# A hybrid decoder layer on eight cores: when down products, transposes, residual passes, the convolution's normalisation and the output product take their turns

## The diff under test

- In a down group only the last two chunks wait for the last products (before: every group after the last product). The stage itself begins when chunk nb-3 is there.
- `turn` comes one quarter later in the first net, after the third quarter's group of the next tile; in the mixer's output it comes after both groups of the next tile; turn 8 after one more group of the second net.
- The last block of the second net uses 8 banks, not 6. VectorE ends tiles 1 to 7 alone, its two passes between the next tile's additions; ScalarE and GpSimd do 512 columns of tile 8 only.
- The attention pipeline advances only at projections and pairs (and once at `taps` 5,1), from one step further on.
- VectorE's twelve residual passes ahead of attention become eight; the other eight of the sixteen go beside the first eight gates. VectorE evacuates the query projections of the second half of the rows.
- The convolution's normalisation is in place in `acc`, no longer through two buffers. The two ScalarE copies of the late taps come among its silus.
- Output product: first (1..5, quarter 0) on the attention half; then, chunk by chunk as the silus end, the other half of the four held groups with the weights of one quarter.
- The nine loads of `r` are spread over the first chunks; the output weights' loads come later; row loads come earlier.

```diff
@@ mixer_pieces
-    out, it = [], -3
+    out, it = [], -2
     for x in p:
-        if it <= NB and (x[0] != "taps" or x[2] == 1):
+        if it <= NB and (x[0] != "taps" or x == ("taps", 5, 1)):
@@ down_group
                 for c in range(nb):
+                    if c >= nb - 2:
+                        PE.wait_ge(prod, (F.f, BLOCK0[fb] + c, len(F.groups) - 1))
                     i = e.matmul(bank[b][:, :], hT[F.f][:, c, col:col + 128], w[:, c, :], start=(c == 0), stop=(c == nb - 1))
@@ ffn
-                    j_end, g_end = todo[-1]
-                    PE.wait_ge(prod, (F.f, j_end, g_end))
+                    PE.wait_ge(prod, (F.f, BLOCK0[fb] + BLOCKS[fb] - 3, len(F.groups) - 1))
...
-                                down_group(F, fb, q, t, 6)
-                                if F.f == 1 and n > 0 and q == 1:
+                                down_group(F, fb, q, t, 6 if F.f == 1 else 8)
+                                if F.f == 1 and n > 0 and q == 2:
                                     turn(1, F.last_tiles[n - 1])
@@ TensorE, end of the mixer
+            PE.wait_ge(aT_ok, NB - 1)
+            out_part(1, 0, 0, 8, 0, True, False)
+            out_part(2, 0, 0, 8, 1, True, False)
+            out_part(3, 0, 0, 8, 6, True, False)
             taps(6, 1, 2)
-            PE.wait_ge(aT_ok, NB - 1)
-            held = [(1, 0, 0), (1, 1, 1), (2, 0, 6), (2, 1, 7), (3, 0, 2)]
-            for n, (t, q, b) in enumerate(held):
-                out_part(t, q, 0, 8, b, True, False)
-                if n == 3:
-                    taps(7, 1, 3)
+            out_part(4, 0, 0, 8, 7, True, False)
+            taps(7, 1, 3)
+            out_part(5, 0, 0, 8, 2, True, False)
             conv_sums(1)
-            PE.wait_ge(cs, (0, 7))
-            for (t, q, b) in held:
-                out_part(t, q, 8, 16, b, False, True)
+            for k in range(8, 16):
+                PE.wait_ge(cs, (0, k - 8))
+                w, landed = out_unit(0, k // 4)
+                PE.wait_ge(landed, ("out", k // 4))
+                for t, b in ((1, 0), (2, 1), (3, 6), (4, 7)):
+                    i = e.matmul(bank[b][:, :], M[:, k, (t - 1) * 128:t * 128], w[:, k % 4, :], start=False, stop=(k == 15))
...
@@ ScalarE
-            conv_silu(0)
+            conv_silu(0, range(0, 2))
             conv_out(7, 1)
+            conv_silu(0, range(2, 8))
             conv_stats(1)
-            conv_silu(1)
+            conv_silu(1, range(8))
@@ VectorE, ahead of attention
+            res_mean(1, 5, rowG, (row_in[0], ("g", 1)))
             affine(1, 0, xb, 0, C_LN1G, C_LN1B)
+            early = [5, 6, 7, 8]
+            for t in early[1:4]:
+                res_mean(1, t, rowG, (row_in[0], ("g", 1)))
+            ev_q(0)
+            ev_q(1)
...
-            early = [5, 6, 7, 8, 1, 2, 3, 4]
             for n, t in enumerate(early):
-                res_mean(1, t, rowG, (row_in[0], ("g", 1)))
+                res_root(1, t, rowB, (res_v, "row"))
...
-            for t in early[0:4]:
-                res_root(1, t, rowB, (res_v, "row"))
@@ VectorE, conv_norm
-                cn.by(e.tensor_tensor(t_t[c % 2][:], acc[:, c, cols], rstd_t[h], ALU.mult), (h, c, 0))
+                cn.by(e.tensor_tensor(part, part, rstd_t[h], ALU.mult), (h, c, 0))
                 DVE.wait_ge(cn, (h, c, 0))
-                cn.by(e.tensor_tensor(t_t[c % 2][:], t_t[c % 2][:], nmr_t[h], ALU.add), (h, c, 1))
+                cn.by(e.tensor_tensor(part, part, nmr_t[h], ALU.add), (h, c, 1))
@@ VectorE, pairs
                     gate(c, g, u)
+                    if u < 4:
+                        res_mean(1, 1 + u, rowG, (row_in[0], ("g", 1)))
+                    elif u < 8:
+                        res_root(1, u - 3, rowB, (res_v, "row"))
@@ VectorE, the end
+            for t in FFN2.last_tiles:
                 for q in range(4):
                     add_down(FFN2, 3, q, t)
+                    if t > 1 and q == 0:
+                        last_mean(t - 1, D)
+                    if t > 1 and q == 1:
+                        last_root(t - 1, D)
                 tile_stats(3, t, (down, (2, 3, 3, t)))
...
+            last_mean(8, YS)
+            last_root(8, YS)
@@ GpSimd, loads of the output weights
-                        for n in range(2, 6):
-                            load_out(n)
-                    if (c, g) == (6, 2):
-                        load(("out", 6)); load(("out", 7))
+                        load_out(2); load_out(3)
+            conv_square(6, 1)
+            POOL.wait_ge(h4_in[1], (7, 1))
+            load_out(4); load_out(5)
+            conv_square(7, 1)
+            load(("out", 6)); load(("out", 7))
@@ SyncE
             for i in range(9):
-                if i == 0:
-                    SP.wait_ge(mm, ("up", 1, 1, 2))
+                SP.wait_ge(mm, ("up", 1, 2 + i, 0))
                 r_in[i].by(e.dma_start(out=r[:, i, :], in_=xr_d[i * 128:(i + 1) * 128, :]), "x")
```

More of the change, by code:

```diff
@@ L26 @@
 HC = 1060
+YS = 1536
 C_LN1G, C_LN1B, C_LN2G, C_LN2B = 0, 16, 32, 48
@@ L184, in one_pass @@
         evq = sig("evq")
+        evd = sig("evd")
         evv = sig("evv")
@@ L228, in one_pass @@
         M = sb("M", [128, KC, TOWN], BF16, at["M"])
-        junk = sb("junk", [128, 512], BF16, at["M"] + 32768)
+        junk = {2: sb("junk", [128, 512], BF16, at["M"] + 32768), 1: sb("junk1", [128, 512], BF16, at["Y"] + 36864 + 46336)}
+        junk[3] = junk[2]
         wring = sb("wring", [128, 4, KC, 128], BF16, at["W"])
@@ L521, in conv_sums @@
                     give(4 + x, i, ("csum", h, x), (cst_v, (h, "nmr")))
+            attn_iter(-3)
             for piece, it in PIECES:
@@ L547, in out_part @@
                     last_use[("out", q, t)] = ("out", t, q)
+            PE.wait_ge(aT_ok, NB - 1)
+            out_part(1, 0, 0, 8, 0, True, False)
+            out_part(2, 0, 0, 8, 1, True, False)
+            out_part(3, 0, 0, 8, 6, True, False)
             taps(6, 1, 2)
-            PE.wait_ge(aT_ok, NB - 1)
-            held = [(1, 0, 0), (1, 1, 1), (2, 0, 6), (2, 1, 7), (3, 0, 2)]
-            for n, (t, q, b) in enumerate(held):
-                out_part(t, q, 0, 8, b, True, False)
-                if n == 3:
-                    taps(7, 1, 3)
-            conv_sums(1)
-            PE.wait_ge(cs, (0, 7))
-            for (t, q, b) in held:
-                out_part(t, q, 8, 16, b, False, True)
-            rest = [(3, 1), (4, 0), (4, 1)] + [(t, q) for t in range(5, 9) for q in range(2)]
+            out_part(4, 0, 0, 8, 7, True, False)
+            taps(7, 1, 3)
+            out_part(5, 0, 0, 8, 2, True, False)
+            conv_sums(1)
+            for k in range(8, 16):
[4 more added lines that the diff above has]
+                    i = e.matmul(bank[b][:, :], M[:, k, (t - 1) * 128:t * 128], w[:, k % 4, :], start=False, stop=(k == 15))
+                    if k == 15:
+                        give(b, i, ("out", t, 0), (outp, (t, 0)))
+            for n, t in enumerate(range(1, 5)):
+                out_part(t, 1, 0, 16, (3, 0, 1, 6)[n], True, True)
+            for k in range(8, 16):
+                PE.wait_ge(cs, (1, k - 8))
+                out_part(5, 0, k, k + 1, 2, False, k == 15)
+            rest = [(t, 0) for t in range(6, 9)] + [(t, 1) for t in range(5, 9)]
             for n, (t, q) in enumerate(rest):
-                if t == 5:
-                    PE.wait_ge(cs, (1, 7))
-                out_part(t, q, 0, 16, (3, 0, 1, 6, 7, 2, 4, 5)[n % 8], True, True)
+                out_part(t, q, 0, 16, (7, 3, 0, 1, 6, 2, 4)[n], True, True)
             for n, t in enumerate(range(1, 9)):
@@ L567, in pe_program @@
                     out_part(t, q, 0, 16, (2 * n + q - 2) % 6, True, True)
-                    if q == 2 and t > 1:
-                        turn(2, t - 1)
+                if t > 1:
+                    turn(2, t - 1)
             def ready2(g):
@@ L579, in first2 @@
                 ffn_group(FFN2, "gate", 0, 0)
+                ffn_group(FFN2, "up", 0, 0)
                 turn(2, 8)
-                ring["n"] = 1
-                for kind, j, g in (("up", 0, 0), ("gate", 1, 0), ("up", 1, 0)):
+                for kind, j, g in (("gate", 1, 0), ("up", 1, 0)):
                     ffn_group(FFN2, kind, j, g)
@@ L631, in last_block @@
                         tile_square(2 * F.f - 1, t, q, (down, (F.f, 3, q, t)))
-                        if F.f == 1 and n > 0 and q == 1:
+                        if F.f == 1 and n > 0 and q == 2:
                             affine(1, tiles[n - 1], xb, tiles[n - 1] * 128, C_LN1G, C_LN1B)
                     tile_root(2 * F.f - 1, t)
-                    if F.f == 2:
-                        ACT.wait_ge(small, (3, t, "nmr"))
-                        yn_a.by(e.activation(r[:, t, 1280:D], r[:, t, 1280:D], AF.Identity, bias=st[:, t, 13:14], scale=st[:, t, 12:13]), t)
+                if F.f == 2:
+                    ACT.wait_ge(small, (3, 8, "nmr"))
```

(130 more changed lines are left out.)

16 lines of the change are left out of this document (9 added, 7 removed).

## The computation

```python
def reference(x, ...):          # x (4, 2048, 2048) float32
    x = layer_norm(A * x + 0.5 * swiglu_ffn(x, w1_gate, w1_up, w1_down), ln1)    # D_FF 5632
    u = x @ w_in + b_in                                                        # 3328 columns
    q, k, v, conv_in = split(u)                        # 16 query heads, 2 key heads of 64
    attn = sliding_window_attention_with_sinks(q, k, v)       # window 128, blocks of 128
    a, g = split(conv_in)                                          # 1024 channels each
    h = depthwise_causal_conv(a * sigmoid(g), 31 taps) + b
    conv = silu(layer_norm(h))                                 # over the 1024 channels
    x = layer_norm(A * x + concat(attn, conv) @ w_out + b_out, ln2)
    return layer_norm(A * x + 0.5 * swiglu_ffn(x, w2_gate, w2_up, w2_down), ln3)
```

## The kernel as it stood

| | us |
|---|---|
| median of 3 runs | 2530.74 |
| lowest run | 2529.6 |
| the profiled execution's own time | 2527.07 |
| its span, slowest core (all: 2519.8 to 2526.0) | 2526.0 |
| TensorE busy | 2352.9 (93%) |
| VectorE busy | 702.1 (28%) |
| ScalarE busy | 429.7 (17%) |
| GpSimd busy | 217.9 (9%) |

### One profiled run, no edit

One profiled execution on the slowest core, in us unless ns is written; L12 is line 12 of the kernel. 1 busy time (PEld: TensorE's weight loads), 2 busy tenths in 40 slices (PEclk: granted clock), 3 DMA queues, 4 the chain that ended last, 5 costly groups with the idle time before them and its releaser, 6 DMA issues.

```text
span 2526.0 us, 33302 instructions; the slowest of 8 cores (2519.8 to 2526.0 us)
## 1 busy us (share of the span) xinstructions
PE 2352.9 (93%) x13114; PEld 1206.0 (48%) x13256; DVE 702.1 (28%) x1350; ACT 429.7 (17%) x1048; POOL 217.9 (9%) x325
## 2 busy tenths in 40 slices
PE   6999999999999999979888498999999999999995
PEld 3555456545654565444555244444444444444442
DVE  0001211121112111677563236342210220021036
ACT  0000000000000001527553226100000000000023
POOL 2000000000000000000122100000000001000014
PEclk9999999999999999999998799999999999999998
DMA  8962146314631364053435550674156307524622
GB/s 140 234 114 51 26 73 113 67 23 70 114 69 23 55 109 88 1 147 58 94 77 107 97 133 1 124 119 100 26 95 116 65 17 123 96 40 70 110 71 100
DMA packets 50984, 212.13 MB, mean 84 GB/s; under 512 B 5776, under 2 KB 8848, under 8 KB 42640
## 3 DMA queue, kind: packets, MB, share of 16 engines
q0 software_dynamic: 38448, 165.30, 38.5%
q1 hardware_dynamic: 12384, 44.70, 5.4%
HBM read 360.51 MB, written 14.75 MB: 149 GB/s over the span
## 4 chain that ended last, share of the span: by engine, by line
PE 82%; DMA 5%; DVE 5%; issue 3%; ACT 3%; POOL 1%; SPq 0%; DVEq 0%; ACTq 0%; POOLq 0%
PE ps L334 49%; PE ps L348 23%; PE ps L544 3%; PE ps L511 3%; DMA xb<-xT 1%; DMA H<-scr 1%; PE ps L416 1%; DMA scr<-hch 1%; ACT junk L614 1%; DMA wring<-w1u 1%; PE ps L502 1%; ACT e L665 1%; PE ps L359 1%; DMA wring<-w1g 1%; DVE stt L892 1%
## 5 line engine op out<-in xcount | busy, mean ns | idle before, releaser
L334 PE MATMUL ps<-xb,wring 128*128 128x384 bf16 x4096 | 669.5, 327 | 8.5 <-DMA wring<-w1g 5.8
L334 PE MATMUL ps<-M,wring 128*128 128x512 bf16 x2759 | 605.6, 379 | 3.0
L334 PEld LDWEIGHTS ps<-xb,wring 128*128 128x128 bf16 x4096 | 401.4, 98 | 276.4 <-issue 12.8
L348 PE MATMUL ps<-dring,hT 128*128 128x512 bf16 x2265 | 497.0, 379 | 9.5 <-DVE hT L771 7.2
L771 DVE TENSOR_TENSOR hT<-sil,ps 128x384 bf16<-128x384 f32 (+1 forms) x220 | 133.5, 608 | 1147.6 <-PE ps L334 1109.7
L334 PEld LDWEIGHTS ps<-M,wring 128*128 128x128 bf16 x2816 | 275.5, 98 | 332.0
L605 ACT ACTIVATE sil<-ps 128x384 f32<-128x384 f32 (+1 forms) x220 | 117.1, 533 | 1664.6 <-PE ps L334 1664.5
L348 PEld LDWEIGHTS ps<-dring,hT 128*128 128x128 bf16 x2312 | 225.8, 98 | 280.4 <-issue 9.0
L788 DVE SCALAR_TENSOR_TENSOR r<-ps,r 128x512 f32<-128x512 f32 x272 | 185.5, 689 | 392.1 <-PE ps L348 389.0
L348 PE MATMUL ps<-dlast,hT 128*128 128x512 bf16 x664 | 147.4, 379 | 9.1 <-DVE r L788 5.8
L511 PE MATMUL ps<-xb,wring 128*128 128x352 bf16 x768 | 125.2, 324 | 0.0
(11 more groups left out here) (120 smaller groups left out, 1095.8 us busy)
## 6 DMA issues: line engine op xcount, KB each, us to landing
wring<-w1g POOLq DMA_DIRECT2D x44, 512.0 KB, 6.5
wring<-w1u POOLq DMA_DIRECT2D x44, 512.0 KB, 7.2
wring<-w2g POOLq DMA_DIRECT2D x44, 512.0 KB, 6.6
wring<-w2u POOLq DMA_DIRECT2D x44, 512.0 KB, 6.8
wring<-win POOLq DMA_DIRECT2D x26, 512.0 KB, 6.2
dring<-w1d POOLq DMA_DIRECT2D x8, 1408.0 KB, 14.8
dring<-w2d POOLq DMA_DIRECT2D x8, 1408.0 KB, 15.7
r<-xr SPq DMA_DIRECT2D x9, 1024.0 KB, 36.6
```

Source lines behind the costliest of these rows:

```text
L334: i = e.matmul(bank[b][:, 0:n], w[:, k, :], xsrc[F.f][:, k, t0:t0 + n], start=(k == 0), stop=(k == KC - 1))
L348: i = e.matmul(bank[b][:, :], hT[F.f][:, c, col:col + 128], w[:, c, :], start=(c == 0), stop=(c == nb - 1))
```

## Timing with the edit

Faster: a run takes 2.3% less time than it did.

| | before | after |
|---|---|---|
| median | 2530.74 us | 2471.85 us |
| ratio of after to before, 95% interval | | 0.977 (0.9747 to 0.9794) |
| span of the profiled execution | 2526.0 | 2470.9 |
| all TensorE waits in the waits view, added | 142.7 | 92.0 |
| TensorE busy | 2352.9 | 2346.4 |

The account below looks back on a forecast made before the run. TensorE, busy 93% of the span, was taken to bound the kernel. Gains of 9 + 13 + 9 + 3 + 8 + 5 + 8 + 6 + 4 = 65 us, less 5 for new waits, led to 2471 us, range 2452 to 2496.

Parts of the forecast that it names:

- new waits: Mixer: residual pass beside each of eight gates, and later loading of the second quarter's four output weights, cost 5 us.
- shifted copies: Convolution taps: late attention steps and later output loads relieve 8 of 29.7 us; the write and read through memory stay.
- the channel sums: Convolution's sums: 11.5 us wait behind eight silus falls to some 3 by in-place norms and earlier tap copy; 8 us.
- 3 for scores: Attention scores: of their remaining waits for VectorE, beyond the one long wait, 3 us go.
- the clock: TensorE's clock, 0.74 in the stretch with most idle time: less idleness gives back perhaps 6 us.
- The down stages' wait for the last product: Eight starts of a down stage: the wait of 9.6 us hides behind the first chunks; counted as 9 us.
- The transposes: Transposes' waits for the normalised tile, 15.8 us with sister rows, hide behind one or two more groups; 13 us.
- The first weights' waits: TensorE's waits of 5.8 and 1.8 us for first weights: spread input loads free them; 5 us.
- The first scores' wait: Scores' one wait of 10.5 us behind twelve residual passes: four now come later; 9 us.
- The tail: End of kernel, set by VectorE: whole passes alone make about 9.8 us a tile, not 10.4; 4 us sooner.
- the adverse case: Mixer: new waits, a few us per gate and some 15 at output weights, eat nearly all gains; 2532 us or more.

## Afterwards

### Why the prediction held in its total and failed in a step

The forecast was 2471 us, a sum of nine gains, of idle time, clock and tail, less 5 us for new waits; 2471.85 was measured. That it came so close is in part luck. The two stages of the mixer from the first convolution pair to the second channel sums gave 5.0 us together (13.4 lost, 18.4 gained), where the terms for them had said 14: 8 for shifted copies, 8 for the channel sums, 3 for scores, less the 5. All other stages gave 50.1, where their terms had said 40, and up to 6 more for the clock. And the gain is 58.9 us between the medians but 55.1 between the two profiled executions, a scatter larger than the miss of 0.85 us.

**The main cause of the measured outcome** is that TensorE stands idle less, at unchanged work: its waits fell from 142.7 to 92.0 us, 50.7 of the 55.1 us by which the span shortened. Isolated by putting one thing back alone: output weights loaded as early as before cost 16.1 us, the transposes of the mixer's output one group earlier 11.8 us, and the residual input's loads all at once 7.0 us. Read from the two timelines and not isolated: the starts of the eight down stages 9.6 us, the first scores' wait 9, the second half's channel sums 7, the tail 3.8. Against these stand the 13.4 us lost in the middle of the mixer.

**Right.** The down stages' wait for the last product, forecast at 9 us, is gone from the waits view (9.6 us). The transposes were forecast at 13: those of the output product gave 11.8 in the run that put them back; those of the first net gave little, as their waits fell only from 5.2 to 3.0 us, all of it one new wait before the last of them. The channel sums' wait fell from 11.5 to 4.3, with 8 forecast. The first weights' waits, 5 forecast, were worth 7.

**Right in size, open in cause.** The first scores' wait of 10.5 us is 1.55, with 9 forecast because four of twelve residual passes (2.3 us each) no longer stand ahead of it. But the passes also begin earlier: 29.9 us ahead of the first scores instead of 15.6, as VectorE no longer waits 7.25 us for a row to land before them. Either would cover most of the wait, and no run parts them. The tail, 4 forecast, gave 3.8: from the start of the last down stage to the end the kernel took 97.1 us before and 93.3 after. The forecast put it down to VectorE's second pass, done alone (2.35 us for 2048 columns) instead of beside GpSimd (2.89 for 1280), with a tile every 9.8 us in place of 10.4. Over the first seven tiles it came every 10.2; about half of the gain is that the kernel ends 6.7 us after the last second pass begins, not 8.6.

**Wrong: the step on the shifted copies.** The taps, the convolution's products, read shifted copies that are written to memory and read back. The prediction said that late attention steps and later output loads would take 8 of the 29.7 us for which the taps waited for them. The wait became 35.1 us. Two opposite effects stood behind one number. The taps of the last channel chunk waited 20.3 us before and 7.5 after; with the output weights' loads put back the reads of the copies land in 11.2 us at the median instead of 2.8 and these taps wait 28.4 us. The taps of the earlier chunks waited 9.4 us before and 27.6 after. A copy's trip takes 16 us in all for the first channel chunk before (issued at 1212.43, taps at 1228.60), and a pair of products with its step fills only part of it. With the attention steps no longer at the taps one step fewer lies within the trip; with them back alone all waits for copies came to 19.5 us, 12.0 of it at the earlier chunks. And one early copy, with the longest wait (10.8 us), took 9.7 us to land at the median against 4.3 to 4.8 for its neighbours: the change had moved two output weights' loads beside it, which no run isolates.

**Mis-sized: new waits in the mixer's middle.** They were given 5 us, for residual passes beside the gates and later output weights. The stretch from the first convolution pair to the first channel sums lost 13.4, taking 233.4 us instead of 220.0, and its growth stood at the copies: their waits there rose by 14.8 us, those for scores and probabilities fell by 2.3. Cutting the residual passes beside the gates to 32 columns, which leaves out most of their work, gave 4.0 us there; moving the attention steps back to the taps as well made it 7.9; 5.5 were not isolated. Moving the steps back alone gave nothing there, though this puts one step more into the stretch, and 4.0 us counted from the first scores. The two hide each other: either one paces the same steps. The prediction named the passes but not that what VectorE saves is waited for again at the copies.

**Mis-sized: the output weights.** As a risk they were some 15 us in the adverse case, as a help a part of the 8 us at the copies. No wait for them came: the held groups' second half runs with no gap above 0.3 us behind the sums. Their later loading was instead the largest single gain among those put back alone, 16.1 us, through the copies of the last chunk.

The clock's term, 6 us, wasn't isolated. A taps piece takes 3.60 us right behind a wait of 7.5 us, at a granted clock of 0.50, the lower of its two levels (1.2 GHz), and 1.91 us without a wait, at 1.00. TensorE's busy time, at unchanged products, fell by 6.5 us. The mean granted clock of the profiled core rose from 0.980 to 0.984. TensorE: Matmul & The Clock Gate in the Trainium skill, Part 1, says that its clock falls to 1.2 GHz when it is idle and comes back with activity; the two durations, near a factor of two apart, agree.

### What to carry to other kernels

Total waits of one kind by their places before they are given a share of a change: here one row held waits of early pieces that grew by 18 us and of late ones that shrank by 13. A small transfer that a stage waits for is to be kept clear of large loads that nobody needs yet; holding back most weights of the next stage until the last small copy had landed was worth 16 us. And when work is spread to fill gaps, ask what each gap was filling: attention steps between a write and its read hid the trip, and passes moved beside them slowed the next step.

### What was not expected of the hardware

A read of a shifted copy, 127 to 136 KB, landed in 2.8 us at the median and in 11.2 with 512 KB loads issued by GpSimd beside it, though SyncE issued the reads. DMA: Bandwidth & Descriptors in the Trainium skill, under "Issuing engines are not separate DMA queues", says that transfers started by ScalarE, SyncE or GpSimd run on the same 16 DMA engines and interleave; these landings agree, by a factor of four.

VectorE's first pass over 1536 columns of the last tile took 1.82 us, and a GpSimd operation that began during it ended 1.12 us after it. The second pass took 2.62 us, begun 0.64 us after that GpSimd operation of 1.65 us. The rest of that operation, 1.0 us, and 1.8 for the pass make 2.8, an estimate: the pass nearly stands still until GpSimd is done. The next GpSimd operation, begun during the second pass, took 2.59 us and again ended 1.12 us after the pass. SBUF — State Buffer in the Trainium skill, under "SBUF: two separate sides", says that the port pair both share is an exclusive lock held for a whole instruction; the second pass agrees within 0.2 us.
